# Residual block on eight cores: gate beside its output, masks on ScalarE, square sums on GpSimd, first norms reordered, seven weight slots

### Which function is being tuned?

```python
# x (8, 4096, 1024) f32; D_CONV 512; 4 heads, q/k sub-heads of 64, values of 128; D_FF 2816; chunk 64
def reference(...):
    h = _rmsnorm(x, g_mix)
    z = einsum('bsd,dc->bsc', h, w_in)
    bc, cc, vc, q, k, va, gc_pre, ga_pre = split(z)
    g_c = sigmoid(gc_pre + b_gate[:1024]); g_a = sigmoid(ga_pre + b_gate[1024:])
    y_c = (bc * causal_depthwise_conv3(cc * vc)) @ w_conv_out
    # q, k: RMSNorm per sub-head, rotary; mask: key // 64 <= query // 64
    # two softmax maps per head, p0 - lam * p1, times va, RMSNorm per head
    y_a = _diff_attention(q, k, va, ...) @ w_attn_out
    x = x + (g_c * y_c + g_a * y_a) @ w_o
    h2 = _rmsnorm(x, g_ffn)
    gt, up = split(h2 @ w_gate_up)
    return x + (silu(gt) * up) @ w_down
```

### Which lines change?

The step list is reordered. Each GA step moves from beside the conv gates of its own iteration to beside the AO step of the next (`chunk_mix`), so h1 gets two buffers; its result stays in scrM and VectorE folds the `+1` into the AO product, where before GpSimd made gateA. YQ and TQ and the last convolution steps move into the mix; two GC steps stand between AO and WO; H2 stands between GC and CO steps. ON and TO come one step later in the attention. The causal masks go from a GpSimd memset to a ScalarE copy of zeros behind the exponential, the sum of squares of WO from VectorE to GpSimd. At the start the first norms are overlapped (NS of tile t ahead of NX of tile t-1), the rotary angles are made for chunk 0 alone and the rest later, and the norms of chunk 1 start earlier. Three down-projection groups of the chunk before last go into the last iteration. There are 7 weight slots for 6, and the scratch of the dynamic DMAs is 4096 for 8192.

```diff
-NW = 6
+SG_SINE = (11, 18, 29, 36)
+
+NW = 7
...
+    yk, tk = [("YK", j, t) for t in range(4)], [("TK", j, t) for t in range(4)]
+    q = [("Q", j, t) for t in range(4)]
     return [("TB", j, 0),
-            ("K", j, 0), v[0], ("K", j, 1), v[1], ("K", j, 2), v[2], ("K", j, 3), ("RK", j, 0), v[3],
-            ("YK", j, 0), ("YK", j, 1), ("Q", j, 0), ("TK", j, 0), c[0], ("TK", j, 1), c[1],
-            ("YK", j, 2), ("Q", j, 1), ("TK", j, 2), c[2], c[3],
-            ("YK", j, 3), ("Q", j, 2), ("TK", j, 3), c[4], c[5],
-            ("Q", j, 3), ("RQ", j, 0), c[6], c[7],
-            ("YQ", j, 0), ("YQ", j, 1), c[8], ("TQ", j, 0), c[9], ("TQ", j, 1), c[10], ("YQ", j, 2), c[11], ("TQ", j, 2)]
+            ("K", j, 0), v[0], ("K", j, 1), v[1], ("K", j, 2), v[2], ("K", j, 3), v[3], c[0], ("RK", j, 0),
+            yk[0], yk[1], c[1], c[2], c[3], tk[0], q[0], yk[2], tk[1], c[4], q[1], yk[3], tk[2], c[5], q[2], c[6], tk[3],
+            q[3], c[7], c[8], ("RQ", j, 0)]
 
 
 def chunk_tail(j):
-    return [("YQ", j, 3), ("TQ", j, 3)]
+
+    yq, tq = [("YQ", j, t) for t in range(4)], [("TQ", j, t) for t in range(4)]
+    c = [("CV", j, n) for n in range(12)]
+    return [[c[9], yq[0], yq[1]], [c[10], tq[0]], [c[11], tq[1], yq[2], yq[3]], [], [tq[2]], [tq[3]]]
 
 
 def chunk_gates(j, xj):
+
     out = []
     for dc in range(8):
-        out += [("GC", j, dc), ("CO", j, dc)]
+        out.append(("CO", j, dc))
+        if dc < 6:
+            out.append(("GC", j, dc + 2))
         if xj >= 0 and dc == 1:
             out.append(("XS", xj, 0))
         if xj >= 0 and dc == 2:
             out.append(("XR", xj, 0))
+        if xj >= 0 and 2 <= dc < 6:
+            out += [("H2", xj, 2 * dc - 4), ("H2", xj, 2 * dc - 3)]
+    return out
+
+
+def chunk_mix(j):
+
+    out = [[("GA", j, 0)], [("GA", j, 1)]]
     for dc in range(8):
-        out += [("GA", j, dc)]
-        if xj >= 0:
-            out.append(("H2", xj, dc))
+        out.append([("AO", j, dc)] + ([("GA", j, dc + 2)] if dc < 6 else []))
     return out
 
 
@@ -76,9 +88,11 @@
     out = []
     for fi in range(NFC):
         out += [("G", j, fi), ("U", j, fi)]
-    for dc in range(8):
-        out += [("D0", j, dc), ("D1", j, dc), ("D2", j, dc)]
-    return out
+    return out + chunk_down(j, 0, 5 if j == NST - 2 else 8)
+
+
+def chunk_down(j, lo, hi):
+    return [(d, j, dc) for dc in range(lo, hi) for d in ("D0", "D1", "D2")]
...
+    late = min(it, 1)
...
-                    chain.extend([(1, ("OH", it, u // 4)), (1, ("ON", it, u // 4)), (2, ("TO", it, u // 4))])
+                    chain.extend([(1, ("OH", it, u // 4)), (1 + late, ("ON", it, u // 4)), (2 + late, ("TO", it, u // 4))])
...
-        out += [("NS", 0, t), ("NX", 0, t), ("N", 0, t)]
-    out += chunk_main(0)
+        out.append(("NS", 0, t))
+        if t >= 1:
+            out += [("NX", 0, t - 1), ("N", 0, t - 1)]
+    out += [("NX", 0, 3), ("N", 0, 3)] + chunk_main(0)
     for it in range(NST + 1):
         dense = []
-        if it >= 1:
-            mix = [("AO", it - 1, dc) for dc in range(8)] + [("WO", it - 1, dc) for dc in range(8)]
-        else:
-            mix = []
+        mix = chunk_mix(it - 1) if it >= 1 else []
+        wo = [("WO", it - 1, dc) for dc in range(8)] if it >= 1 else []
         if it < NST:
             tail = chunk_tail(it)
-            gates = chunk_gates(it, it - 1)
-            if it >= 1:
-                dense += mix[:1] + tail[:1] + mix[1:3] + tail[1:] + mix[3:]
-                dense += gates
-            else:
-                dense += gates[:1] + tail[:1] + gates[1:3] + tail[1:] + gates[3:]
+            for n in range(10):
+                dense += (mix[n] if it >= 1 else []) + (tail[n] if n < len(tail) else [])
+            dense += [("GC", it, 0), ("GC", it, 1)] + wo + chunk_gates(it, it - 1)
         else:
-            dense += mix + [("XS", it - 1, 0), ("XR", it - 1, 0)] + [("H2", it - 1, dc) for dc in range(8)]
+            dense += sum(mix, []) + wo + chunk_down(it - 2, 5, 6) + [("XS", it - 1, 0)] + chunk_down(it - 2, 6, 7)
+            dense += [("XR", it - 1, 0)] + [("H2", it - 1, dc) for dc in range(8)] + chunk_down(it - 2, 7, 8)
         if it >= 1:
             dense += chunk_ffn(it - 1)
         if it + 1 < NST:
-            at = len(dense) - (46 if it >= 1 else 4)
-            dense = norm_in(dense, it + 1, at, 5 if it >= 1 else 2)
+            at = len(dense) - 46 if it >= 1 else 1
+            dense = norm_in(dense, it + 1, at, 5 if it >= 1 else 3)
...
-    nc = bass.Bass("TRN2", target_bir_lowering=False, dynamic_dma_scratch_size=8192)
+    nc = bass.Bass("TRN2", target_bir_lowering=False, dynamic_dma_scratch_size=4096)
...
-        h1 = sb("h1", [128, 8, T], BF16)
+        h1 = sb("h1", [128, 2, 8, T], BF16)
         h2 = sb("h2", [128, 8, T], BF16)
-        gateA = sb("gateA", [128, 8, T], BF16)
...
+        zer = sb("zer", [128, 2, 64], BF16)
...
+        def x1(j):
+            return x1_last if j == NST - 1 else x1_big
...
+            if j <= 1:
+                return big[:, 20:22, :].rearrange("p a b -> p (a b)")
...
-            nc.sync.dma_start(out=cst[:], in_=cst_d).then_inc(sm["cst"], 16)
             for t in range(4):
+                if t == 1:
+                    nc.sync.dma_start(out=cst[:], in_=cst_d).then_inc(sm["cst"], 16)
                 nc.sync.dma_start(out=x_tile(0, t), in_=x_d[t * 128:(t + 1) * 128, :]).then_inc(sm["xs%d" % t], 16)
-            sp.wait_ge("sin", 2)
-            nc.sync.dma_start(out=cs_d, in_=trf).then_inc(sm["cs"], 16)
...
+                if kind == "GC" and j == 0 and i == 3:
+                    sp.wait_ge("sin", 4)
+                    nc.sync.dma_start(out=cs_d, in_=trf).then_inc(sm["cs"], 16)
...
-                elif kind == "GA":
-                    po.wait_ge("ta", 8 * j + i + 1)
-                    po.wait_ge("ao", 8 * (j - 1) + i + 1)
-                    po.wait_ge("pm", masks)
-                    gates += 1
-                    nc.gpsimd.tensor_scalar(out=gateA[:, i, :], in0=scrU[:, i % 2, 0:T], scalar1=1.0, scalar2=None,
-                                            op0=ALU.add).then_inc(sm["ga"], 1)
-                elif kind == "S":
-                    for k in (i, i + 1):
-                        u, kts, is_first, is_last = tb.part[k]
-                        if is_last:
-                            m = 128 * (len(kts) - 1)
-                            po.wait_ge("ex", k + 1)
-                            po.wait_ge("pl", ropes)
-                            po.wait_ge("ga", gates)
-                            masks += 1
-                            nc.gpsimd.memset(Pb[64:128, k % 4, :, m:m + 64], 0.0).then_inc(sm["pm"], 1)
+                elif kind == "WO" and i >= 1:
+                    po.wait_ge("xsq", 8 * j + i + 1)
+                    po.wait_ge("xa", 7 * j + i - 1)
+                    nc.gpsimd.tensor_tensor(out=scrM[:, 0, :], in0=scrM[:, 0, :], in1=scrM[:, 1 + i % 2, :],
+                                            op=ALU.add).then_inc(sm["xa"], 1)
...
-                        pe.wait_ge("pm", 16 * j + u + 1)
+                        pe.wait_ge("mk", 16 * j + u + 1)
...
-            for k in (1, 0):
-                ac.wait_ge("sg", 3 + 9 + (8 if k == 0 else 0))
-                nc.scalar.activation(out=trg[:, :, k], in_=trg[:, :, k], func=AF.Sin).then_inc(sm["sin"], 1)
+
+            def sine(piece, kd, lo, hi):
+                ac.wait_ge("sg", SG_SINE[piece])
+                nc.scalar.activation(out=trg[:, lo:hi, kd], in_=trg[:, lo:hi, kd], func=AF.Sin).then_inc(sm["sin"], 1)
+
+            sine(0, 1, 0, 1)
+            sine(1, 0, 0, 1)
...
-                    if j >= 1:
+                    if j >= 2:
                         ac.wait_ge("pe_d", G["CO", j - 1, 7] + 1)
-                    nc.scalar.activation(out=x_junk(i), in_=x_tile(j, i), func=AF.Square,
+                    else:
+                        ac.wait_ge("sqx", 4 * j + i)
+                    nc.scalar.activation(out=x_junk(j, i), in_=x_tile(j, i), func=AF.Square,
...
+                    if key == ("TQ", 0, 1):
+                        sine(2, 1, 1, NST)
+                    elif key == ("TQ", 0, 3):
+                        sine(3, 0, 1, NST)
...
-                    ac.wait_ge("mx", 8 * j + 7 + i % 2)
-                    if i >= 2:
-                        ac.wait_ge("ga", 8 * j + i - 1)
-                    nc.scalar.activation(out=scrU[:, i % 2, 0:T], in_=bank(*key)[:], func=AF.Tanh, bias=hb[:, 8 + i:9 + i],
+                    if i >= 3:
+                        ac.wait_ge("am", 8 * j + i - 2)
+                    else:
+                        ac.wait_ge("rq", 24 * min(j + 2, NST) - 8)
+                        ac.wait_ge("bg", NFC * j)
+                    nc.scalar.activation(out=scrM[:, i % 3, :], in_=bank(*key)[:], func=AF.Tanh, bias=hb[:, 8 + i:9 + i],
...
+                        if is_last:
+                            ac.wait_ge("ex", k + 1)
```

(93 more changed lines are left out.)

43 lines of the change are left out of this document (13 added, 30 removed).

### What does the profiler show before the change?

How to read it: one execution, slowest core, us unless ns; L and a number is a source line. 1 busy time by engine, 2 the same in 40 slices (tenths; PEclk the granted TensorE clock), 3 DMA queues, 4 the chain that set the end, 5 groups by cost and what they waited for, 6 DMA issues and landing times.

```text
span 2638.1 us, 48323 instructions; the slowest of 8 cores (2615.9 to 2638.1 us)
## 1 busy us (share of the span) xinstructions
PE 2287.1 (87%) x17024; PEld 1178.9 (45%) x17024; DVE 1084.1 (41%) x2277; ACT 1028.2 (39%) x1693; POOL 418.9 (16%) x516
## 2 busy tenths in 40 slices
PE   3777798668999699987999789997899988999889
PEld 1233343333444254543555445554455544555344
DVE  4436433255343633345333553325433254222442
ACT  3143233122443154343544335444455444655210
POOL 3325031050202220040100402004020040200000
PEclk9678899879999899998999899999999999999989
DMA  7953689834345253544335343352433534323634
GB/s 179 175 129 92 195 186 225 226 119 160 128 141 181 80 176 129 163 137 143 114 127 177 106 146 110 121 177 98 153 105 120 166 110 136 97 89 114 209 118 156
DMA packets 121915, 376.94 MB, mean 143 GB/s; under 512 B 13520, under 2 KB 14416, under 8 KB 121552
## 3 DMA queue, kind: packets, MB, share of 16 engines
q1 hardware_dynamic: 112896, 341.86, 39.4%
q0 software_dynamic: 8784, 31.99, 7.9%
HBM read 339.19 MB, written 66.58 MB: 154 GB/s over the span
## 4 chain that ended last, share of the span: by engine, by line
PE 65%; DVE 13%; DMA 10%; issue 6%; ACT 4%; POOL 1%; DVEq 1%; SPq 1%; ACTq 0%; POOLq 0%
PE bank L661 19%; PE bank L628 13%; PE bank L668 9%; PE ob L694 8%; PE sc L679 5%; PE bank L614 4%; DMA wS<-wblk 3%; DMA wsc<-wS 2%; PE bank L645 2%; DMA xr<-xT 2%; DMA out<-xr 2%; PE bank L633 2%; DVE scrM L974 1%; DVE scrU L958 1%; PE bank L639 1%
## 5 line engine op out<-in xcount | busy, mean ns | idle before, releaser
L661 PE MATMUL bank<-h,wS 128*128 128x512 bf16 x2816 | 655.4, 384 | 15.3 <-DVE h L997 11.1
L790 ACT ACTIVATE Pb<-sc 128x768 bf16<-128x768 f32 (+3 forms) x576 | 516.5, 951 | 298.2 <-PE sc L679 298.1
L628 PE MATMUL bank<-h,wS 128*128 128x512 bf16 x1792 | 467.7, 412 | 21.6 <-DMA wS<-wblk 13.0
L661 PEld LDWEIGHTS bank<-h,wS 128*128 128x128 bf16 x2816 | 268.6, 99 | 306.6 <-issue 32.8
L694 PE MATMUL ob<-Vs,Pb 128*128 128x129 bf16 x4224 | 338.2, 222 | 8.5 <-ACT oS L795 6.1
L668 PE MATMUL bank<-big,wS 128*128 128x512 bf16 x1408 | 325.1, 380 | 9.6 <-DMA wS<-wblk 7.8
L694 PEld LDWEIGHTS ob<-Vs,Pb 128*128 128x128 bf16 x4224 | 265.0, 99 | 107.1 <-issue 19.5
L628 PEld LDWEIGHTS bank<-h,wS 128*128 128x128 bf16 x1792 | 180.8, 105 | 234.6 <-issue 98.7
L1002 DVE SCALAR_TENSOR_TENSOR scrM<-scrM,bank 128x512 f32<-128x512 f32 x176 | 120.8, 686 | 374.3 <-ACT scrM L783 374.3
L574 POOL MEMSET Pb<- 64x128 bf16 x128 | 25.5, 200 | 1516.2 <-ACT Pb L790 1514.4
L783 ACT ACTIVATE scrM<-bank 128x512 f32<-128x512 f32 x176 | 105.0, 597 | 316.2 <-PE bank L661 316.0
(11 more groups left out here) (123 smaller groups left out, 1853.2 us busy)
## 6 DMA issues: line engine op xcount, KB each, us to landing
wS<-wsc SPq DMA_DIRECT2D x427, 512.0 KB, 3.8
wS<-wblk POOLq DMA_DIRECT2D x61, 512.0 KB, 10.7
wsc<-wS SPq DMA_DIRECT2D x61, 512.0 KB, 10.1
xr<-xT SPq DMA_DIRECT2D x64, 256.0 KB, 5.2
x1s<-big SPq DMA_DIRECT2D x64, 256.0 KB, 5.2
xr<-x1s SPq DMA_DIRECT2D x64, 256.0 KB, 4.0
out<-xr SPq DMA_DIRECT2D x64, 256.0 KB, 3.9
xs<-x SPq DMA_DIRECT2D x26, 512.0 KB, 4.5
```

The source lines that it names most:

```text
L628: ins = nc.tensor.matmul(bank(*key)[:], lhsT=w_(hf, j, o + k), rhs=h1[:, k, :], start=(k == 0), stop=(k == 7))
L661: ins = nc.tensor.matmul(bank(*key)[:], lhsT=w_(H_GU + i, j, o + k), rhs=h2[:, k, :], start=(k == 0), stop=(k == 7))
L790: nc.scalar.activation(out=Pb[:, k % 4, :, 0:w], in_=sc[k % 2][:, :, 0:w], func=AF.Exp, scale=0.125).then_inc(sm["ex"], 1)
```

### How fast was the old version?

| | |
|---|---|
| time, median of 3 runs | 2628.66 us (2627.39 to 2743.07) |
| profiled execution | 2639.19 us, span of its slowest core 2638.1 us |
| TensorE matmul | 2287.1 us busy, 87% of the span, 17024 instructions |
| VectorE | 1084.1 us, 41% |
| ScalarE | 1028.2 us, 39% |
| GpSimd | 418.9 us, 16% |
| mean granted TensorE clock of the slowest core | 0.937 |
| chain that ended last | PE 65%, DVE 13%, DMA 10%, issue 6%, ACT 4% |

### Did it help?

Change in run time: -7.0%.

| | before | after |
|---|---|---|
| times | 2627.4, 2628.7, 2629.4 us | 2443.4, 2445.5, 2448.7 us |
| ratio, 95% interval | | 0.9305 [0.9284, 0.9326] |

2629 x 0.9305 is 2446 us, against a forecast of 2440. The change takes off 183 us.

The account below looks back on a forecast made before the run. TensorE was taken to bound the kernel, busy 2287 of 2638 us, the rest nearly all waits, mostly at chunk seams. 2629 - 178 (waits) - 25 (clock) - 5 (tail) + 20 (new waits) is about 2440 us, between 2370 and 2530.

Parts of the forecast that it names:

- The rotary term: Between rotary chain and its transposes: other steps there, with GpSimd freed of gates and masks, save about 70 of 90 us.
- ON and TO: In the attention: one step later gives TensorE about two more microseconds of other work each time, saving about 50 of 81 us.
- First norms: At the start: overlapped first norms and short angle tables save about 30 of TensorE's 56 us wait.
- Two gate steps (GC) ahead of the output projection (WO): Before the output projection: two gate steps there save nearly all of TensorE's 28 us wait for the mixed gates.
- The clock, 25 us: At the seams between chunks: granted clock 0.83 against 1.00 in the feed-forward; fuller seams give back 25 us or so.
- New waits, 20 us: Waits moved elsewhere and new stalls of VectorE at H2 may cost 20 us.
- 178 + 5 - 20: 178 us saved from four TensorE waits, 5 from a shorter serial tail, 20 lost to moved waits and new VectorE stalls.
- The rival: casts held back by the halved scratch: First two iterations: one cast in flight, 61 casts need 653 us, perhaps 100 too many; about 2700 us; slower given 0.02.

### Why was the prediction right, and which of its steps missed?

**The main cause.** The change saves 183 us (0.9305 [0.9284, 0.9326]) because TensorE gets other matmuls to do while short results come back to it at the seams between chunks, and because it keeps its clock by that: in two close variants of the changed kernel (masks on GpSimd, first norms in the old order; medians of six cores) it is idle 130 to 140 us less than the 351 of before and busy some 46 us less for the same matmuls. The largest single part is the order of the rotary steps: with the K, Q and convolution steps alone put back into the old order, the kernel took 2525 to 2535 us, so about 80 of the 183 us. There TensorE waited 130 us for the scaled Q and K tiles, against 27 in the changed kernel.

**The rotary term, about 70 of a wait of 90 us.** The size roughly holds: 63 us of wait went, and putting the old order back cost 77 to 83 us, of which 54 to 64 are idle time and 17 are clock. One reason named for it does not hold. The prediction gave it to covering matmuls and to GpSimd freed of gates and masks. With the masks back on GpSimd the kernel took 2444.5 us, as the changed one does, with 3.8 us of wait for these tiles. With the old order and a GpSimd free of both, the wait was larger than ever. The gates on GpSimd were not put back on their own, but in the kernel before neither VectorE nor any other engine waited for a rotation. What TensorE waited for is VectorE: in the longest wait with the old order, 9.9 us, it had the rsqrt of four tiles, a convolution and the attention's combination in its queue ahead of the scaling, while GpSimd had been done for 9 us.

**ON and TO (normalise and transpose the attention output) one step later, about 50 us.** The wait fell as forecast (81 to about 31 us), but undoing this step cost only 25 to 32 us, loosely known from two runs (2470 and 2485 us). It raised the wait by 71 us while two other waits of 20 and 8 us went away. What a wait gives when it is removed can be much less than its total in the list.

**First norms, about 30 of 56 us.** The wait fell by 23 us, and its rows say where: 4.6 at the first tile (25.5 to 20.9), 8.1 at the three behind it, which is the overlap, and 10.4 at the norms of chunk 1. With the first four norms alone in the old order the kernel took 6 us more by the times and nothing more by the ratio. The short angle tables and the early norms of chunk 1 were not undone. By the first feed-forward matmul the new kind is 50 to 58 us ahead (354.1 us before; 304.5 with the first four norms put back in the old order, 295.8 with the masks put back on GpSimd), and that stretch holds the start and the first two seams.

**Two gate steps (GC) ahead of the output projection (WO), nearly all of 28 us.** 22 us of wait went. With WO put right behind the attention's projection (AO) the kernel was 19 us slower, though this wait was only 13 us longer (15.2 against 2.5; with every other wait ahead of the same matmuls it is 16). The other half of the 28 was gone already, most likely by the GA steps that now stand between the AO steps; no run undid those.

**The clock, 25 us, was mis-sized.** By the medians of six cores TensorE was busy 2274 us before and 2228 in two close variants of the changed kernel (first norms in the old order, masks on GpSimd): 46 us for the forecast 25. With the old rotary order it is 2245, so 17 of the 46 hang on that order.

**New waits, 20 us, were mis-sized too, and the weights had no term.** The prediction's terms for waits come to 178 + 5 - 20 = 163 us; idle time fell by 130 to 140. The changed kernel with the first norms in the old order shows these waits of TensorE:

```profile
PE bank L638 <- ACT kT L758: 20.4, 4, 5.4
PE bank L624 <- DVE scrU L977: 17.5, 6, 4.9
...
PE bank L678 <- DVE xr L1041: 9.8, 2, 7.8
PE bank L671 <- DVE big L1036: 9.4, 1, 9.4
...
PE bank L638 <- DVE byT L994: 6.6, 7, 2.0
...
PE bank L643 <- DVE big L1015: 5.9, 3, 2.6
...
PE bank L624 <- ACT scrZ L752: 5.3, 1, 5.3
```

They come to 75 us, against some 6 for the same kinds before: about 70 us new, not 20. In part this is made good by waits for weights, which the sum left out (37.5 us before, 10.8 in that variant). So the waits gave less than forecast and the clock more, and the sum held because these misses cancel: 2440 forecast, about 2446 measured. A seam of the same variant, in stretches of 20 us (columns PE, PEld, DVE, ACT, POOL busy, granted clock, DMA share, GB/s), shows what is left:

```profile
1040.00:1060.00 20.00, 20.00 (x168) 10.69 (x166) 11.57 (x21) 11.96 (x19) 14.49 (x15) 1.00 0.47 171
1060.00:1080.00 20.00, 13.82 (x73) 6.47 (x71) 14.20 (x19) 4.08 (x8) 8.96 (x8) 0.83 0.17 60
1080.00:1100.00 20.00, 14.82 (x65) 6.48 (x66) 15.90 (x34) 6.25 (x17) 9.99 (x10) 0.83 0.32 100
1100.00:1120.00 20.00, 19.59 (x112) 8.99 (x111) 13.21 (x23) 7.76 (x12) 0.00 (x0) 1.00 0.41 138
```

In the two middle stretches TensorE is busy 14 to 15 of 20 us at 0.83, a mean of 1.2 and 2.4 GHz, while VectorE is busy 14 to 16; on either side the clock is 1.00 (2.4 GHz).

**The rival: casts held back by the halved scratch, 2700 us.** It did not happen: 2446 us. With six slots and the old scratch together the kernel is 5 to 7 us slower, not faster. The seventh slot took away some 20 us of waits for weights. The two were not put back one by one.

**What adds up.** Undone one at a time: the rotary order 80, ON and TO 25, the first norms 0 to 6, the slot 6, WO behind AO 19, the masks 0, some 130 to 135 us of 183. Parts undone singly need not add up. What is left, about 50 us, would belong to parts that no run undid: the angle tables and early norms of chunk 1, GA beside AO with its product on VectorE, the square sums on GpSimd, H2 between the gates, and the reordered end. For the end the waits give a hint: in its last stretch the kernel before waited 7.4 us for the square sum and 6.3 for h2, the changed one with the first norms in the old order 2.8 and 1.6. That is argued from the lists, not shown by a run.

### What carries over to other kernels?

Where an in-order engine list hands short results back to TensorE, find the engine whose queue holds the last of them (here VectorE, with rsqrt chains and a convolution in front) and put whole groups of independent matmuls between the producer and TensorE's use; that was worth more here than moving work between engines, of which the masks gave nothing measurable. Do not price a wait at its total in the list: undoing one step raised a wait by 71 us and the time by about 25. Look for the waits that come up in place of the old ones; here they were 70 us. Count the clock as a gain of its own beside the waits, as the same matmuls were busy some 46 us less once the gaps were filled. And compare several cores before and after, as the slowest one alone gave anything from 39 to 61 us for this.

### What did the runs show of the hardware?

Small VectorE operations can become several times longer while GpSimd works. VectorE's timeline in the kernel before has the same rsqrt twice, for K while GpSimd rotates tiles (from 1152) and for Q when it does not (from 1195):

```profile
1153.64 1.07 DVE L817 TENSOR_TENSOR ss<-ss 128x32 f32<-128x32 f32 x1
1154.81 1.30 DVE L819 SCALAR_TENSOR_TENSOR ss<-ss 128x32 f32<-128x32 f32 x1
1156.22 0.76 DVE L821 TENSOR_TENSOR ss<-ss 128x32 f32<-128x32 f32 x1
...
1195.60 0.19 DVE L817 TENSOR_TENSOR ss<-ss 128x32 f32<-128x32 f32 x1
1195.90 0.19 DVE L819 SCALAR_TENSOR_TENSOR ss<-ss 128x32 f32<-128x32 f32 x1
1196.19 0.19 DVE L821 TENSOR_TENSOR ss<-ss 128x32 f32<-128x32 f32 x1
```

and GpSimd's timeline beside the first of them:

```profile
1153.34 1.32 POOL L553 TENSOR_TENSOR scrZ<-scrZ,tabs 128x512 f32<-128x512 f32 x1
1154.80 1.26 POOL L557 TENSOR_TENSOR scrZ<-scrZ,rot 128x512 f32<-128x512 f32 x1
```

The operation of 1.30 us starts at 1154.81 and lasts as long as the GpSimd operation that starts at 1154.80 for 1.26; with GpSimd idle it takes 0.19. The chain of eight took 7.0 us (1152.0 to 1159.0) in place of 2.2 (1194.7 to 1197.0), in front of the scaled K tile that TensorE waited 6.2 us for. Not each one is hit: the operation ahead of these, at 1153.34, took 0.19. The Trainium skill, GPSIMD Engine Reference, section Specifications, says that GpSimd's SBUF interfaces are shared with VectorE, with contention for VectorE instructions in a 2-port mode or with two SBUF inputs; the rows of the two-input operations agree. The chain's first two operations, with one input (TENSOR_SCALAR), took 0.54 and 0.58 us beside GpSimd and 0.17 and 0.18 without. So the rotations on GpSimd, though nothing waited for them, can reach TensorE by way of VectorE's short operations. No run took this contention away, so what it costs in all is open.
